# A decoder layer: sweeps moved from the gate stage into the attention, and the merge of tokens 0-1023 spread over the attention of tokens 1024-2047

**Profiler page.** How to read it: one execution, slowest core, us unless ns; L and a number is a source line. 1 busy time by engine, 2 the same in 40 slices (tenths; PEclk the granted TensorE clock), 3 DMA queues, 4 the chain that set the end, 5 groups by cost and what they waited for, 6 DMA issues and landing times.

```text
span 720.2 us, 11650 instructions; the slowest of 8 cores (711.8 to 720.2 us)
## 1 busy us (share of the span) xinstructions
PE 644.8 (90%) x3210; PEld 287.9 (40%) x3210; DVE 412.4 (57%) x658; ACT 404.8 (56%) x686; POOL 282.7 (39%) x284
## 2 busy tenths in 40 slices
PE   3698988968889998899999999999999899999993
PEld 1243433423444444444444344444444244444441
DVE  4567667755677788988898961221112122224776
ACT  0456664564343323888878886676767822223664
POOL 4645233533321311222111213343534246574896
PEclk9899998989999999999999999999999999999997
DMA  8973133401021111000000002222233359950844
GB/s 257 285 236 102 30 89 90 117 30 59 31 59 32 59 58 57 5 1 2 2 1 2 0 1 89 89 88 89 87 101 110 112 187 327 326 182 30 273 167 175
DMA packets 30477, 72.73 MB, mean 101 GB/s; under 512 B 3536, under 2 KB 15824, under 8 KB 30288
## 3 DMA queue, kind: packets, MB, share of 16 engines
q1 hardware_dynamic: 29984, 71.54, 31.6%
q10 hardware_dynamic: 432, 0.45, 0.2%
HBM read 61.43 MB, written 8.39 MB: 97 GB/s over the span
## 4 chain that ended last, share of the span: by engine, by line
PE 71%; ACT 9%; issue 7%; DVE 6%; DMA 4%; POOL 1%; DVEq 0%; SPq 0%; ACTq 0%; POOLq 0%
PE ps L761 27%; PE ps L1043 9%; PE ps L1075 8%; PE ps L1056 7%; PE ps L944 6%; PE ps L988 4%; PE ps L978 3%; ACT tmp L1216 3%; DMA wst<-xTc 3%; PE ps L776 2%; ACT ZA L1169 2%; DVE ZA L1378 1%; DVE mx L1447 1%; ACT tmp L1222 1%; DMA wst<-w_v 1%
## 5 line engine op out<-in xcount | busy, mean ns | idle before, releaser
L761 PE MATMUL ps<-xTb,wbf 128*128 128x512 bf16 x896 | 209.9, 381 | 10.5 <-ACT tmp L1157 6.7
L1216 ACT ACTIVATE tmp<-ps 128x512 bf16<-128x512 f32 (+1 forms) x320 | 158.5, 531 | 38.2 <-PE ps L1043 15.9
L761 PEld LDWEIGHTS ps<-xTb,wbf 128*128 128x128 bf16 x896 | 85.4, 98 | 112.2 <-issue 12.9
L1443 DVE TENSOR_REDUCE mx<-ps 128x2 f32<-128x1024 f32 x96 | 114.0, 1217 | 11.6 <-PE ps L944 11.0
L1043 PE MATMUL ps<-qT,kT 97*128 97x512 bf16 (+1 forms) x320 | 105.0, 346 | 16.1 <-ACT tmp L1216 12.1
L1056 PE MATMUL ps<-tmp,Vp 128*128 128x512 bf16 (+1 forms) x320 | 98.5, 346 | 0.1
L944 PE MATMUL ps<-kT,qT 96*128 96x512 bf16 (+2 forms) x320 | 88.4, 348 | 10.4 <-DVE mx L1447 5.7
L1420 DVE SCALAR_TENSOR_TENSOR ZA<-ZA,ps 128x512 f32<-128x512 f32 x32 | 22.0, 688 | 99.2 <-PE ps L978 71.8
L1447 DVE TENSOR_REDUCE mx<-ps 128x1 f32<-128x128 f32 (+3 forms) x128 | 56.5, 485 | 34.6 <-PE ps L947 33.7
L708 POOL TENSOR_TENSOR tmp<-tmp,ZA 128x512 f32<-128x512 f32 x16 | 20.2, 1265 | 140.3 <-ACT tmp L1229 140.3
L613 POOL CAST wbf<-wst 128x1024 bf16<-128x1024 f32 x49 | 50.7, 1037 | 53.3 <-PE ps L761 49.3
(11 more groups left out here) (149 smaller groups left out, 901.2 us busy)
## 6 DMA issues: line engine op xcount, KB each, us to landing
wst<-w_g SPq DMA_DIRECT2D x49, 512.0 KB, 3.6
out<-xTb SPq DMA_DIRECT2D x15, 512.0 KB, 2.7
tmp<-w_g SPq DMA_DIRECT2D x11, 512.0 KB, 8.5
kT<-x SPq DMA_DIRECT2D x8, 512.0 KB, 6.4
wst<-xTc SPq DMA_DIRECT2D x7, 512.0 KB, 8.2
wst<-w_o SPq DMA_DIRECT2D x7, 512.0 KB, 8.2
qT<-xTc SPq DMA_DIRECT2D x6, 512.0 KB, 10.2
ZA<-x SPq DMA_DIRECT2D x5, 512.0 KB, 9.5
```

The costliest lines, as they stand in the source:

```text
L761: i = e.matmul(dst, lhsT=lhsT[:, dk, :], rhs=xTb[:, dk, ts(tc)], start=dk == 0, stop=dk == 7)
L1216: e.activation(out=PT[slot % NP][:, c0:512], in_=ps[:, slot % 2, c0:512], func=AF.Exp, scale=QSCALE).then_inc(a_exp, 1)
L1443: e.tensor_reduce(out=mx[u % 2][:, 2 * i:2 * i + 2, seg], in_=ps[:, b:b + 2, :], axis=X, op=ALU.max).then_inc(v_max, 1)
```

**Timings so far.**

| | before |
|---|---|
| median of 3 runs | 722.26 us (720.83 to 749.59) |
| profiled execution | 721.74 us, span of its slowest core 720.2 us |
| spans of all cores | 711.8 to 720.2 us |
| mean granted TensorE clock of the cores | 0.979 to 0.987 |
| PE busy | 644.8 us (90%) |
| DVE busy | 412.4 us (57%) |
| ACT busy | 404.8 us (56%) |
| POOL busy | 282.7 us (39%) |

**Computes.**

```python
def reference(x, ...):                      # x: (8, 2048, 1024) float32, one layer
    h = x @ w_in + b_in
    c_q, c_kv, k_pe, z_a, u, v, z_b, g_a, g_b = split_columns(h)
                                            # 384, 128, 32, 512, 512, 512, 512, 1024, 1024 wide
    y_a = mla_attention(c_q, c_kv, k_pe, ...) * silu(z_a)      # 8 heads, causal softmax
    y_b = gelu(u) * (tril(w_s) @ layer_norm(gelu(v)) + b_s) * silu(z_b)   # in chunks of 128 tokens
    merged = sigmoid(g_a) * (y_a @ w_oa) + sigmoid(g_b) * (y_b @ w_ob)
    return layer_norm(2**0.25 * x + merged @ w_out)
```

**Patch.** The projections zb and u get three PSUM banks each (0-2 and 3-5) in place of two (0-1 and 2-3), and no sweep stands between them. Sixteen sweeps (all of token block 0) remain ahead of the attention, one behind each za; the other 144 are paced over the units before 30. Sweeps from the fifth on alternate between the bank pairs 4-5 and 6-7 (before: one pair for the first 40). As soon as unit 15 is gated, at the sweep number TURN, sweeps go back to the pair 4-5 and the merge tiles of tokens 0-1023 begin on banks 6 and 7, paced over the exponentials of the units from 16 on; when no sweep is left the tiles use four banks. From unit 16 on (before: 24) ScalarE copies the softmax sums and takes one logarithm for each pair of units. ScalarE gets small activations that load a function's table ahead of its first use. The za activations wait for the last `v_yb` only from the fourth part on.

```diff
 def work_order():
     def sweeps(n):
-            plan.append(("max",) + groups[group][0:2] + (group,))
+            plan.append(("max",) + groups[group][0:2] + (group, 4 if group < ONE_PAIR else 4 + 2 * (group % 2)))
     for p in range(4):
         if p == 0:
-            plan += [("zb", 0, 0), ("zb", 0, 1), ("u", 0, 0), ("u", 0, 1)]
-            sweeps(1)
-            for what, tc in (("zb", 2), ("zb", 3), ("u", 2), ("u", 3)):
-                plan.append((what, 0, tc))
-                sweeps(1)
-            sweeps(1)
+            plan += [(what, 0, tc) for what, tc in (("zb", 0), ("zb", 1), ("zb", 2), ("u", 0), ("u", 1), ("u", 2),
+                                                    ("zb", 3), ("u", 3))]
             continue
         for tc in range(NT):
             plan += [("mix", p - 1, tc), ("zb", p, tc)]
-            sweeps(1)
         plan.append(("yb", p - 1))
-        for tc in range(NT):
-            plan.append(("u", p, tc))
-            sweeps(2 - tc % 2)
+        plan += [("u", p, tc) for tc in range(NT)]
...
             plan.append(("za", q, tc))
-            sweeps(2 if q else 1)
+            sweeps(1)
...
-    LAST = 24
+    LAST = len(UNITS) - 2
+    FROM = 16
...
-            choice.append((max(sweep_end[group - 2] + SIGNAL - pe - 48, 0), 0 if late else 3, "max"))
-        elif tile < len(tiles) and 7 in gated:
+            before = sweep_end[group - (2 if turn is None else 1)]
+            choice.append((max(before + SIGNAL - pe - 48, 0), 0 if late else 3, "max"))
+        if turn is None and 7 in gated and gated[7] <= pe and group % 2 == 0:
+            turn = group
+        if tile < len(tiles) and turn is not None:
             what, it = tiles[tile]
-            ready = max(gated[7], freed.get((what, it - 1), sweep_end[-1]) + SIGNAL)
-            late = merged * late_exps < late_weighed * all_tiles
-            choice.append((max(ready - pe - 48, 0), 0 if late else 3, "tile"))
+            if what == "ga":
+                wide = group == len(groups)
+            before = {"ga": ("a", it - 1), "gb": ("b", it - 1), "a": ("ga", it), "b": ("gb", it)}[what]
+            if wide:
+                before = (what, it - 1)
+            ready = max(gated[7], freed.get(before, sweep_end[turn - 1]) + SIGNAL)
+            if merged * late_exps < late_weighed * all_tiles or slot == len(slots):
+                choice.append((max(ready - pe - 48, 0), 0, "tile"))
...
+            bank = (4 if wide else 6) + ("ga", "gb", "a", "b").index(name) % (4 if wide else 2)
+            plan.append((name, it, bank))
...
+            def bank_free(it, k, b):
+
+                if it >= EARLY:
+                    w.wait_ge((a_m, v_m)[k // 2], 2 * (it - 2) + k % 2 + 1)
+                elif b == 4 + k and k < 2:
+                    w.wait_ge(v_max, max_done[len(max_done) - 1])
+                    w.wait_ge(a_m, 2 * (it - 1) + k + 1)
+                elif k < 2:
+                    w.wait_ge(v_max, max_done[TURN - 1])
+                    w.wait_ge(v_m, 2 * (it - 1) + k + 1)
+                elif it in wide:
+                    w.wait_ge(v_m, 2 * (it - 1) + k - 1)
+                else:
+                    w.wait_ge(a_m, 2 * it + k - 1)
...
-                    if n >= 2:
-                        w.wait_ge(a_zb, n - 1)
-                    project(ring(2 * p), tc, ps[:, n % 2, :]).then_inc(p_zb, 1)
+                    if n == 2:
+                        w.wait_ge(v_v1, V_DONE[2])
+                    w.wait_ge(a_zb, n - 2)
+                    project(ring(2 * p), tc, ps[:, n % 3, :]).then_inc(p_zb, 1)
...
-                    if n < 2:
-                        w.wait_ge(v_v1, V_DONE[2 + n])
-                    else:
-                        w.wait_ge(a_u, n - 1)
-                    project(ring(2 * p + 1), tc, ps[:, 2 + n % 2, :]).then_inc(p_u, 1)
+                    if n < 3:
+                        w.wait_ge(v_v1, V_DONE[3 + n])
+                    w.wait_ge(a_u, n - 2)
+                    project(ring(2 * p + 1), tc, ps[:, 3 + n % 3, :]).then_inc(p_u, 1)
...
+            def table(func):
+
+                w.wait_ge(g_const, 3)
+                e.activation(out=small[:, 44:45], in_=onesf[:, 0:1], func=func).then_inc(a_tl, 1)
+                w.wait_ge(a_tl, next(tables))
...
+                table(AF.Gelu_apprx_tanh)
...
+                table(AF.Silu)
...
+            table(AF.Ln)
...
                     if q:
                         w.wait_ge(p_mix, 16)
+                    if q == 3:
                         w.wait_ge(v_yb, 16)
...
-                                 func=AF.Ln if u < 24 else AF.Copy).then_inc(a_ln, 1)
+                                 func=AF.Ln if u < SUMS_COPIED else AF.Copy).then_inc(a_ln, 1)
```

More of the change, by code:

```diff
@@ L59 @@
 ZORD = (3, 0, 1, 2)
-ONE_BANK = 40
+ONE_PAIR = 4
+SUMS_COPIED = 16
 EARLY = 16
@@ L131, in work_order @@
     tile = 0
+    turn = None
     all_sweeps = sum(sweep_time(n) for n in range(group, len(groups)))
@@ L134, in work_order @@
     all_tiles = 2 * len(tiles)
-    late_exps = sum(exp_time(n) for n in range(len(slots)) if LAST <= slots[n][0])
+    late_exps = sum(exp_time(n) for n in range(len(slots)) if FROM < slots[n][0])
     swept = weighed = late_weighed = merged = 0
@@ L167, in work_order @@
                 weighed += exp_time(slot)
-            else:
+            if u >= FROM and turn is not None:
                 late_weighed += exp_time(slot)
@@ L180, in work_order @@
                 if u % 2 == 1:
-                    act += 1510 + (4500 if u >= LAST else 0)
+                    act += 1510 + (7500 if u >= FROM else 0)
                     pool = max(pool, act + SIGNAL) + 6100
@@ L185, in work_order @@
             name, it = tiles[tile]
-            plan.append((name, it))
+            bank = (4 if wide else 6) + ("ga", "gb", "a", "b").index(name) % (4 if wide else 2)
+            plan.append((name, it, bank))
             pe += 4096 if name in ("ga", "gb") else 2048
@@ L197, in work_order @@
             u, k, i, seg = groups[group]
-            plan.append(("max", u, k, group))
+            plan.append(("max", u, k, group, 4 if turn is not None else 4 + 2 * (group % 2)))
             pe += sum(max(a, 144) for a in sweep_tiles(group)) + (288 if seg == UNITS[u][0] else 0)
@@ L206, in work_order @@
                 row_there[u] = dve + 12000
-    return plan
+    return plan, turn
 def build():
@@ L339, in merge_of, with tile_bank @@
             return (it % 16) // 2, 2 * (it // 16) + it % 2
[L341 to L347, removed]
+        def tile_bank(it, k):
+            return 4 * (it % 2) + k
         lnG, lnB = Vp[:, 6144:8192].bitcast(F32), Vp[:, 8192:10240].bitcast(F32)
@@ L376, in build @@
         a_nv = sem("a_nv")
+        a_tl = sem("a_tl")
         v_nv = sem("v_nv")
@@ L461, in closes @@
             return None
-        plan = work_order()
+        plan, TURN = work_order()
         NSLOT = sum(1 for s_ in plan if s_[0] == "s")
@@ L472, in build @@
                 max_done[s_[3]] = max_done.get(s_[3] - 1, 0) + (2 if seg == UNITS[s_[1]][0] else 1)
-        def sweep_bank(n):
-            return 4 if n < ONE_BANK else 4 + 2 * (n % 2)
+        wide = [s_[1] for s_ in plan if s_[0] == "ga" and s_[2] == 4]
         def kbank(tc, i):
@@ L925, in mixed, with sweep @@
                 i.then_inc(p_mix, 1)
-            def sweep(u, k_, g):
+            def sweep(u, k_, g, b):
                 c, h = UNITS[u]
                 i, seg = unit_groups(c)[k_]
-                b = sweep_bank(g)
                 if g == 0:
-                    w.wait_ge(v_v1, V_DONE[5])
+                    w.wait_ge(a_u, 16)
                     w.wait_ge(d_kpe, 64)
                     w.wait_ge(d_rot, 128)
-                elif g <= ONE_BANK:
+                elif g <= ONE_PAIR or g > TURN:
                     w.wait_ge(v_max, max_done[g - 1])
@@ L948, in sweep, with gate @@
                 j.then_inc(p_max, 1)
-            def gate(it):
-                b, last = merge_bank(it), bank_last(it)
+            def bank_free(it, k, b):
[11 more added lines that the diff above has]
+                    w.wait_ge(a_m, 2 * it + k - 1)
+            def gate(it, k, b):
                 m, tc = merge_of(it)
-                if it == 0:
-                    w.wait_ge(v_max, max_done[len(max_done) - 1])
                 if it == EARLY:
@@ L958, in gate, with product @@
                     w.wait_ge(a_ln, 32)
[L959 to L971, removed]
+                w.wait_ge(g_cast, g_in[group_of(it, k)])
+                bank_free(it, k, b)
+                project(ring(group_of(it, k)), tc, ps[:, b, :]).then_inc((p_ga, p_gb)[k], 1)
+            def product(it, k, b):
                 m, tc = merge_of(it)
@@ L975, in product @@
                 w.wait_ge(g_ya, 8 * tc + 8)
-                w.wait_ge(v_m, 2 * last + 1)
+                w.wait_ge(v_yb, 16)
+                bank_free(it, 2 + k, b)
                 for p in range(4):
[L978 to L989, removed]
```

(53 more changed lines are left out.)

**Forecast.** The prediction took TensorE's queue as the limit, with only its idle time to win or lose: 722.3 - 3.5 (first zb wait) - 7 (gate-stage sweeps) - 3 (merge beside attention), about 709 us, range 699 to 721.

**After the run.** New time over old: 1.041, so slower.

The changed kernel takes 750.7 us (747.54 to 777.65, 4 runs) against 721.55 us of the kernel before on the same chip. The ratio is 1.041, with an interval of 1.033 to 1.048: slower by 4.1%, where I had forecast 709 us and at most 721. (One run of the four had the cores of one die at a lower clock; the ratio leaves it out.)

A forecast was written before the change was run, and what follows sets the result against it.

The forecast's parts named there:

- 3 us from merge tiles placed beside the sweeps: Attention after the first 96 slots: merge work fills part of TensorE's 12.0 us of waits before score matmuls, winning 3 us.
- the single pair: Attention beside the merge: with one bank pair for sweeps every score row may come late, part of the 730 us case.
- only TensorE's idle time can be won or lost: Whole change: it removes no matmul and TensorE's queue is the limit, so only its idle time can change.
- the strongest way to end slower: Attention: 48 sweeps load VectorE, rows come late, more table loads; some 18 us added, about 730 us; slower by over 2%: 0.08.
- 3.5 us from two more PSUM banks ahead of the first activation: Ahead of the gates: six banks let two more gate tiles run in TensorE's 6.7 us wait for zb, winning 3.5 us.
- 7 us from sweeps leaving the gate stage: Gate stage: of 5.7 + 4.0 us of waits for maxima, 2 to 3 us stay, so 7 us are won.

The follow-up runs named there:

- the merge half: New merge from unit 15, sweeps on one pair from there, with the gate stage of the kernel before: 749.1 us, ratio 1.040 against the kernel before.
- the gate half: Changed kernel's gates and 48 moved sweeps, merge behind the last sweep, two bank pairs throughout: 713.07 us, ratio 0.991 against the kernel before.

**Why the prediction was wrong.**

- **The main cause, which the forecast had as a gain.** I expected 3 us from merge tiles placed beside the sweeps, since they would fill TensorE's idle time. They didn't: the new merge alone, with the old gate stage, takes 749.1 us against 719.3 us before (ratio 1.040), as much as the measured loss of 4.1%. From unit 15 on, sweeps have one bank pair, so that each waits for VectorE to read the one before it, and the order offers a merge tile only when it is due. Where no tile is due and the scores between two sweeps are missing or too short, TensorE idles for up to 1.5 us before a sweep. With only that rule of offering undone, on the same single pair, the kernel takes 726.1 us against 719.3 us before: of the loss of 29.2 us, some 22 us come back.
- **One bank pair beside the merge, the step that failed.** The prediction named the single pair, but only as a way for score rows to come late in its worst case; its sum has no term for a sweep that waits for the sweep before it. That term measured 24.7 us, where the kernel before had 0.6 us in its attention. Two sweeps in a row on one pair start 2.08 us apart, 1.23 us of that the reduction on VectorE, and TensorE idles for 1.48 us of it. The missing second pair doesn't show in VectorE's busy time, 129.5 of the 252 us in which the attention runs beside the merge (345 to 597 us). With the new gates and the merge behind the last sweep the kernel takes 713.1 us; when 92 of its sweeps are put on one pair, with nothing beside them but the attention's own matmuls, it takes 779.2 us. Once tiles may be taken early, about 13 us are left of the price of the merge half (726.1 against 713.1 us). The 11.4 us of waits for maxima in that run all come after its last early tile, at 489 us. The table loads for the softmax sums and the earlier merge are in these 13 us too, and weren't told apart.
- **The clock, a second step that failed.** I held that only TensorE's idle time can be won or lost. With the same 3210 matmuls its busy time grew from 644.8 to 660.4 us. On the slowest core, after gaps of 1.48 us in a row, the granted clock fell to 1.2 GHz, and a gate tile of eight matmuls took 3.62 us, against 1.89 us at 2.4 GHz. That core, with a mean clock of 0.94 from 345 to 597 us, took 747.7 us, and another, with the same waits and 0.99, took 733.9 us. The Trainium skill, page "TensorE: Matmul & The Clock Gate", section "A second HAM failure mode: psum-queue depth-cycling", says that small idle gaps between groups of matmuls, from cycling through PSUM banks, can make the clock swing between its two levels. The trace agrees: the tile behind two such gaps took 3.62 us.
- **The moved sweeps.** I gave as the strongest way to end slower that 48 more sweeps of some 1.2 us would crowd VectorE in the attention. The kernel ended slower still than the 730 us of that case, but not by this: with the sweeps moved and the merge left behind the last one, it took 713.1 us against 719.3 us.
- **The gates.** I expected 3.5 us from two more PSUM banks ahead of the first activation, and the wait fell from 6.7 to 3.5 us. I expected 7 us from sweeps leaving the gate stage; the 9.7 us of waits for maxima there went to nothing, and in that stage TensorE was busy for 83.3 of 85 us in place of 102.2 of 112 us. The mechanism was right. The sum of both, 10.5 us, was still too high for the kernel as a whole, as the gate half with its longer attention gave 6.2 us in all: in that run 3.8 us of waits for maxima stand in the attention, and TensorE is busy 2.4 us longer (647.2 against 644.8).
- **What stays open.** The two halves, measured alone, give a gain of 6.2 us and a loss of 29.8 us, some 24 us together, where the whole change lost 29.2 us. With the old gates and tiles not held back, the waits for maxima are as in the kernel before, and it is still 14 us slower (734.2 against 720.0 us). No run takes these two apart.

**What to carry to other kernels.**

Taking one of two buffers from a producer and its consumer changes the rate from the slower one's time to that of the whole round; work out that round (here 2.08 us for 1.23 us of VectorE) and see that enough other work can stand in each round, up to the last (here the filler ran out with 30 sweeps to come). A pace for filler work should say when it is late, and not forbid it where the engine would wait otherwise: held-back tiles cost 6 us in the kernel before and some 22 us in the changed one. And when a change has two halves, the one that fills idle time on paper has to be run alone.

**What the runs showed that I had not expected.**

On the slowest core the granted clock was at its lower level after two gaps of 1.48 us in a row. With 36.5 us of waits for maxima on the slowest core (92 sweeps on one pair, the merge behind them) the eight cores had mean clocks of 0.938 to 0.946, with 3.8 us (two pairs) 0.975 to 0.983. Cores that run the same program and wait alike don't fall alike: in the changed kernel all eight wait between 24 and 26 us for maxima, and their mean clocks go from 0.960 to 0.982, so that the slowest core pays more than the median one.
